# Levels 5 to 7, key transposes and states of the GLA head pairs moved to earlier slots between projection matmuls

### What is the reference?

```python
def mixer_hgrn2_gla(x, s_hgrn, s_gla, lb, w_in, w_gk2, b_gk, gn_a, gn_b, w_out):
    qa, fa, ia, ga, qb, kb, vb, lrb, gb = split_cols(x @ w_in, AB_SIZES)
...
    log_a = jax.nn.log_sigmoid((lrb @ w_gk2 + b_gk).astype(F32)) / GLA_GATE_NORM
    ob, s_gla = chunk_gated_linear_attention(heads(qb * (DK_B ** -0.5), H_B), heads(kb, H_B),
                                             heads(vb, H_B), heads(log_a, H_B), s_gla)
    ob = merge(rmsnorm(ob, gn_b)) * jax.nn.silu(gb)
    return jnp.concatenate([oa, ob], axis=-1) @ w_out, s_hgrn, s_gla

# in chunk_gated_linear_attention, per chunk (b is the cumulated log gate):
        att = jnp.einsum('bhtk,bhtsk,bhsk->bhts', qc, rel, kc)     # rel = exp(b[t] - b[s]), causal
        o = (jnp.einsum('bhts,bhsv->bhtv', att, vc)
             + jnp.einsum('bhtk,bhkv->bhtv', qc * jnp.exp(b), S))
        S = (jnp.exp(b_last)[..., 0, :, None] * S
             + jnp.einsum('bhsk,bhsv->bhkv', kc * jnp.exp(b_last - b), vc))
```

### What was edited?

It moves slots on TensorE, one `picked` on VectorE and one copy on ScalarE. In both pairs the scores of levels 5 and 6 go one quarter and two quarters earlier, those of level 7 one quarter, the key transposes one quarter, the prompt state one quarter and the samples' state one quarter, which leaves a quarter of projection matmuls between the samples' state and the first head's outputs. ScalarE copies the samples' transposed keys out before, not after, the weight split of unit 4. VectorE copies level 6 out before the second gate's steps. The groups of one head (`ns == 1`) keep their order.

```diff
                     (2, 0): [v(1, True)], (2, 1): [v(1, False)], (2, 2): [lambda: scores(3)],
-                    (3, 0): [lambda: scores(4)], (3, 2): [lambda: scores(5)],
-                    (4, 0): [lambda: scores(6)], (4, 1): [lambda: scores(7)],
-                    (4, 2): [lambda: turn_kl(True)], (4, 3): [lambda: turn_kl(False)],
-                    (5, 0): [state_prompt], (5, 1): [state_sample, lambda: outputs(0)],
+                    (3, 0): [lambda: scores(4)], (3, 1): [lambda: scores(5)], (3, 2): [lambda: scores(6)],
+                    (4, 0): [lambda: scores(7)], (4, 1): [lambda: turn_kl(True)], (4, 2): [lambda: turn_kl(False)],
+                    (4, 3): [state_prompt], (5, 0): [state_sample], (5, 1): [lambda: outputs(0)],
                     (5, 2): [lambda: head_norm(ns, i, pair, 0)], (5, 3): [lambda: outputs(1)],
...
             turn_out(klt, True)
+            if ns == 2:
+                turn_out(klt, False)
             if following:
                 step(2 * ns)
-            turn_out(klt, False)
+            if ns == 1:
+                turn_out(klt, False)
...
                 picked(5)
                 level(7)
+                picked(6)
                 gate_scaled(1)
                 split(n + 5)
                 gated(1)
...
                 split(n + 3)
                 gated(0)
-            picked(6)
+                picked(6)
```

### Where does the old version spend its time?

One profiled execution on the slowest core, in us unless ns is written; L12 is line 12 of the kernel. 1 busy time (PEld: TensorE's weight loads), 2 busy tenths in 40 slices (PEclk: granted clock), 3 DMA queues, 4 the chain that ended last, 5 costly groups with the idle time before them and its releaser, 6 DMA issues.

```text
span 2691.5 us, 51468 instructions
## 1 busy us (share of the span) xinstructions
PE 2623.7 (97%) x19038; PEld 2504.2 (93%) x19038; DVE 1793.0 (67%) x2817; ACT 1336.4 (50%) x2376; POOL 1396.0 (52%) x1503
## 2 busy tenths in 40 slices
PE   7999999999999999999999999999999999999997
PEld 7999999999889999999999999797988789999996
DVE  7878865654547787757878865262636267787755
ACT  6565655332246566555665654232223246566553
POOL 4777743542317778713777754130304035878722
PEclk9999999999999999999999999999999999999998
DMA  3223222121122323232233234242424322323231
GB/s 132 90 88 106 92 91 92 57 88 50 56 64 80 101 90 94 93 103 72 72 106 94 85 105 157 83 170 79 144 101 144 117 101 74 98 86 104 89 103 51
DMA packets 109048, 255.76 MB, mean 95 GB/s; under 512 B 12496, under 2 KB 37216, under 8 KB 108800
## 3 DMA queue, kind: packets, MB, share of 16 engines
q1 hardware_dynamic: 96192, 206.73, 24.5%
q0 software_dynamic: 12608, 45.75, 4.6%
HBM read 227.65 MB, written 24.77 MB: 94 GB/s over the span
## 4 chain that ended last, share of the span: by engine, by line
PE 87%; DVE 7%; ACT 3%; issue 3%; DVEq 0%; ACTq 0%
PE ps L1055 41%; PE ps L621 19%; PE ps L599 15%; PE ps L712 2%; PE ps L915 1%; PE ps L979 1%; ACT wh L1188 1%; PE ps L923 1%; DVE wl L1769 1%; DVE ff_hidden_sums L2116 1%; DVE ff_x_low L1992 1%; PE ps L900 1%; DVE ff_x_sums L1984 1%; PE ps L795 1%; PE ps L943 1%
## 5 line engine op out<-in xcount | busy, mean ns | idle before, releaser
L2013 DVE TENSOR_TENSOR wl<-ps,wh 128x512 fp32r<-128x512 f32 (+1 forms) x480 | 303.5, 632 | 132.5 <-ACT ps L1370 62.9
L1769 DVE TENSOR_TENSOR wl<-raw,wh 128x1024 fp32r<-128x1024 f32 x167 | 227.8, 1364 | 202.9 <-ACT wh L1188 196.8
L1055 PE MATMUL ps<-ff_x_high,wh 128*128 128x288 f32 x1152 | 339.2, 294 | 3.6 <-DVE wl L2013 3.6
L1055 PE MATMUL ps<-ff_x_low,wh 128*128 128x288 f32 x1152 | 339.9, 295 | 0.0
L1055 PE MATMUL ps<-ff_x_high,wl 128*128 128x288 f32 x1152 | 339.1, 294 | 0.0
L1188 ACT ACTIVATE wh<-raw 128x1024 fp32r<-128x1024 f32 x168 | 177.3, 1055 | 308.9 <-PE ps L599 157.9
L1370 ACT ACTIVATE ps<-ff_w_sums 128x512 f32<-128x512 f32 (+1 forms) x352 | 190.9, 551 | 264.1 <-POOL ff_w_sums L2782 262.0
L621 PE MATMUL ps<-xh,wh 128*128 128x288 f32 x1248 | 295.1, 318 | 16.2 <-DVE wl L1769 11.3
L2013 DVE TENSOR_TENSOR ff_more_low<-ps,ff_more_high 128x512 fp32r<-128x512 f32 (+1 forms) x348 | 219.1, 630 | 77.6 <-POOL ff_more_high L2758 60.2
L621 PE MATMUL ps<-xh,wl 128*128 128x288 f32 x1248 | 269.1, 297 | 0.0
L621 PE MATMUL ps<-xl,wh 128*128 128x288 f32 x1248 | 268.2, 297 | 0.0
(11 more groups left out here) (403 smaller groups left out, 7333.2 us busy)
## 6 DMA issues: line engine op xcount, KB each, us to landing
raw<-in_w SPq DMA_DIRECT2D x169, 512.0 KB, 3.5
raw<-in_w SPq DMA_DIRECT2D x288, 256.0 KB, 2.6
raw<-in_w SPq DMA_DIRECT2D x192, 192.0 KB, 2.4
rS<-in_s_ret POOLq DMA_DIRECT2D x28, 512.0 KB, 7.3
out_ret_s<-rS POOLq DMA_DIRECT2D x28, 512.0 KB, 3.8
x<-in_xT SPq DMA_DIRECT2D x8, 288.0 KB, 6.1
out_yT<-x SPq DMA_DIRECT2D x8, 288.0 KB, 2.5
S<-in_s_hgrn POOLq DMA_DIRECT2D x4, 512.0 KB, 3.9
```

What stands on the lines that cost most here:

```text
L1055: last = nc.tensor.matmul(bank(w, q), lhsT=slot(w, q, wt)[:, t], rhs=rhs, start=(k == 0 and (wt, r) == (0, 0) and q in (1, 5, 2)), stop=(k ...
L1769: nc.vector.tensor_tensor(wl[:, n.mod(2), :], raw[:, n.mod(NRAW), :], wh[:, n.mod(2), :], ALU.subtract)\
L2013: nc.vector.tensor_tensor(slot(w, q, 1)[:, c], src[:, c], slot(w, q, 0)[:, c], ALU.subtract)\
```

### How long did it take before?

| what | before |
|---|---|
| time, median of 3 (range) | 2694.04 us (2693.13 to 2700.48) |
| profiled execution: time / span | 2693.27 / 2691.5 us |
| TensorE busy (share of the span) | 2623.7 us (97%) |
| VectorE / ScalarE / GpSimd busy | 67% / 50% / 52% |
| mean granted TensorE clock | 0.992 |
| TensorE's waits in the stretch of the GLA pairs (590 to 745 us) | 1.6 us for VectorE's copy by mask (L1826), 0.8 us for ScalarE's head root (L1525), 0.8 us for ScalarE's copy of the transposed keys (L1225) |

### Did it help?

About level: a run takes 0.26% more time than it did.

The changed kernel took 2703.28 us in the median of 10 runs (2700.57 to 2706.18), the kernel before 2693.94 us in 10 (2693.00 to 2704.74). The ratio over all runs is 1.0026, 95% interval 1.0015 to 1.0036: about 7 us slower. (The two medians lie 9.3 us apart, since the runs of the kernel before spread over 12 us; the text goes by the ratio.) The profiled execution took 2701.86 us with a span of 2700.1 us.

A forecast was written before the change was run, and what follows sets the result against it. TensorE was taken to bound the kernel; waits of 2.8 + 0.8 + 1.5 - 1.55 made about 3.5 us more, less 0.5 us for the clock, giving 2697 us, range 2690 to 2702.

The forecast's parts named there:

- the level-6 scores: Both GLA pairs: TensorE waits for VectorE's level-5 copy, about 2.8 us in the second pair and 0.8 us in the first.
- the samples' state: First pair: TensorE waits about 1.5 us, since VectorE sums the prompt state only behind a split and the new keys.
- the old wait of 1.55 us: Second pair: the level-7 scores' 1.55 us wait for VectorE's level-6 copy goes, as that copy comes before the second gate's steps.
- the 0.8 us for the transposed keys: Second pair: TensorE's existing 0.8 us wait for the transposed keys stays in kind.
- the clock's term: First pair: setting samples' state and outputs apart may win back the low clock's loss; 0.5 us was taken back.
- The fall that the moved slots were to win back: First pair, behind samples' state and outputs: the clock fell to 0.61 for 4.1 us, which separation may win back.
- The size of one fall, 1.7 us: First pair: the clock's fall to 0.61 for 4.1 us was worth some 1.7 us.
- a longer wait can cost as much: TensorE's clock: a longer wait may cost as much as the some 1.7 us that setting the two apart may win back.
- The other side: GLA pairs: earlier level-5 copy, new waits under 1 us, 1.55 us wait and low clock gone, 2691 us; over 0.3% faster 0.04.

### Why the kernel became slower, and where the prediction stood

**The main cause.** TensorE works almost without a pause in the two GLA pairs, and the new slots made it run ahead of VectorE, whose program order around them hadn't changed. It waited 1.04 us in the first pair and 2.96 us in the second for VectorE to copy the level-5 scores out, since a weight split and a gate's product of 1.2 to 1.8 us each stood ahead of that copy; and 1.22 us for the sum of the prompt's states, which stood behind a split and the next keys. These waits made the pairs' sum 6.5 us, where it was 3.2 us before. With level 5 copied ahead of the split and the gate, and the states summed ahead of the next split, the same slots took 0.9979 of the kernel before (0.9969 to 0.9989) instead of 1.0026 (1.0015 to 1.0036): mending VectorE's order moved the time by 0.47%, some 13 us, and turned the loss into a gain. About half of that is the waits (5.0 us in the traces, 6 us at an equal clock), the rest came with a higher granted clock. Either mend alone brought back about 5 us. What was slow were not the slots but the two places in VectorE's order that no longer fitted them.

**What held: the waits.** The prediction took the level-6 scores to wait 2.8 and 0.8 us, the samples' state 1.5 us, the old wait of 1.55 us for the level-6 copy to go and the 0.8 us for the transposed keys to stay in kind. Measured were 2.96 and 1.04, 1.22, none, and 0.45 us. Its sum was 3.5 us more; the trace has 3.3 us more. At the same mean clock of 0.990 the changed kernel's three runs took 2701.3 us and the kernel before 2696.9, that is 4.4 us more; all runs, brought to that clock by 1.7 us per 0.001, differ by 3.4 us. This was no luck: every term is within 0.4 us of what was measured.

**What failed: the clock's term.** The prediction had TensorE's clock give 0.5 us back, because samples' state and outputs were moved apart. It cost about 3 us instead (7.0 less 3.4 to 4.4): the mean granted clock of the runs was 0.9887, where 35 other runs of the kernel before had 0.9902. In the profiled execution the first pair had three falls to the lower level (1.2 of 2.4 GHz) that gave away 6.6 us, where before it had two that gave away 3.2 us. The fall that the moved slots were to win back, behind the first head's outputs, became twice as long (3.4 us for 1.7), and it did so in all three kernels in which the samples' state waited 1.2 us ahead of it; where that wait was removed or never arose it gave away 1.7 us or nothing. The third fall directly followed the level-6 scores that had waited 1.04 us, at a place that had run at full clock; two other kernels with the same wait had no fall there, so this one may be chance. The size of one fall, 1.7 us, was right; that a longer wait can cost as much was said in the prediction and left out of the sum. That put it at 2697 us, 3 over the kernel before, where it became 7: by the ratio about 2701 us on the same base, near the upper end of the range, and by its own median 2703.3 us, above it.

**What of that is shown.** That the waits cause a slowdown at an equal clock is shown: over seven kernels the difference at that clock went from -2.6 to +3.4 us with the sum of waits from -1.7 to +3.3, within 1 us of it in each. That the lower clock hangs on the waits and not on the slots is supported but not settled. With all slots and no new wait of over 0.2 us the mean clock was 0.9909 (0.9895 for the kernel before beside it), and the falls behind the waits of 1.2 and 3 us were there in each kernel that had these waits. But with the level-6 waits alone removed the mean clock was still 0.9889, and most of what that kernel's trace gave away in the pairs, 8.5 us, lay behind the outputs of the second pair, where it had no new wait of over 0.2 us; why is open.

**The other side.** The way in which the prediction saw the kernel become faster, at 2691 us, was that the level-5 copy comes early, the waits stay under 1 us and the low clock goes. With the copy and the states' sum brought forward it took 2692.4 us, which is 0.9979 of the 2698.2 us that the kernel before took beside it, or about 2688 us on the base of 2694; the trace shows the waits gone, but two falls of 1.7 us still in the first pair.

### What carries over to other kernels?

When work is moved to earlier slots on a full engine, write down for each slot when the engine that must free its buffer gets there in its own program order, and move that order too; here the order made for the old slots cost 7 us, and the new slots with a mended order gave 5.7 us. A wait of 1 to 3 us on TensorE among narrow matmuls is to be priced with what the clock may lose behind it, here nothing, 1.7 or 3.4 us. Compare runs at the same granted clock before a difference of a few microseconds is laid to a cause.

### What was not expected of the hardware?

Part of VectorE's lateness may come from GpSimd. In the first pair of the changed kernel this product, which takes 0.42 us at level 7, took 1.61 us, and it ended 0.3 us after a subtraction of GpSimd that had begun just ahead of it (timelines of VectorE and GpSimd). The change didn't bring this: in the kernel before the same product took 1.63 us beside the same subtraction. The rows of the changed kernel:

```profile
634.59 1.61 DVE L1853 TENSOR_TENSOR decay<-decay 128x256 f32<-128x256 f32 x1 [0.52 <-POOL gL L2692]
...
634.51 1.40 POOL L2730 TENSOR_TENSOR hid_low<-go,hid_high 128x576 fp32r<-128x576 f32 x1
```

The Trainium skill, page "SBUF — State Buffer", section "SBUF: two separate sides", says that VectorE and GpSimd share a pair of ports as an exclusive lock, which an operation of VectorE with two SBUF inputs needs while GpSimd reads; the two rows agree with it. No run here moved the GpSimd operation, so its share of the waits wasn't measured.
